# Choice of keys behind two modulation pieces in the first main turn; slots 2 and 3 change places from the gate stage on

**Trace summary.** How to read it: one execution, slowest core, us unless ns; L and a number is a source line. 1 busy time by engine, 2 the same in 40 slices (tenths; PEclk the granted TensorE clock), 3 DMA queues, 4 the chain that set the end, 5 groups by cost and what they waited for, 6 DMA issues and landing times.

```text
span 1983.4 us, 26579 instructions
## 1 busy us (share of the span) xinstructions
PE 1863.6 (94%) x9971; PEld 1093.8 (55%) x9971; DVE 689.6 (35%) x1341; ACT 420.5 (21%) x598; POOL 246.5 (12%) x125
## 2 busy tenths in 40 slices
PE   4599989999899999998699999999999999999995
PEld 0187678888899999797433333333333333333331
DVE  0011586686434434334542222222222222222223
ACT  1001111111332332433111211211112112112111
POOL 1000000000555555474000000000000000000000
PEclk7789999999899999999599999999999999999997
DMA  9934568784766766795489999999999999999991
GB/s 398 406 107 149 190 212 290 225 279 153 247 203 217 257 203 213 242 291 195 202 362 424 425 414 417 422 415 417 420 414 419 419 415 418 417 415 423 415 397 43
DMA packets 230585, 624.31 MB, mean 315 GB/s; under 512 B 10240, under 2 KB 186392, under 8 KB 187032
## 3 DMA queue, kind: packets, MB, share of 16 engines
q1 hardware_dynamic: 228784, 619.34, 81.8%
q10 hardware_dynamic: 1772, 4.59, 0.6%
HBM read 621.80 MB, written 2.10 MB: 315 GB/s over the span
## 4 chain that ended last, share of the span: by engine, by line
PE 86%; DMA 6%; DVE 5%; ACT 1%; issue 1%; DVEq 0%; SPq 0%; ACTq 0%
PE bank_A L1113 22%; PE bank_T L1099 11%; PE bank_A L760 11%; PE bank_L L1065 6%; PE bank_L L950 6%; DMA weight_slots<-in_w_ada 5%; PE bank_OM L1088 4%; PE bank_A L966 3%; PE bank_A L967 3%; PE bank_A L965 3%; PE bank_T L1088 3%; DVE ada_acc L1212 2%; PE bank_L L1074 2%; PE bank_A L1127 1%; PE bank_A L1019 1%
## 5 line engine op out<-in xcount | busy, mean ns | idle before, releaser
L1113 PE MATMUL bank_A<-weight_slots,region_m 128*64 128x512 f32 x2048 | 452.0, 594 | 1.2 <-ACT region_m L708 1.2
L1113 PEld LDWEIGHTS bank_A<-weight_slots,region_m 128*64 128x64 f32 x2048 | 144.2, 137 | 299.1 <-issue 299.1
L760 PE MATMUL bank_A<-region_a,weight_slots 128*128 128x256 f32 x1344 | 300.6, 385 | 2.3 <-DVE region_a L1240 2.3
L760 PEld LDWEIGHTS bank_A<-region_a,weight_slots 128*128 128x128 f32 x1344 | 258.0, 193 | 40.9 <-issue 5.7
L1099 PE MATMUL bank_T<-weight_slots,region_m 128*64 128x512 f32 x1024 | 232.3, 595 | 1.5 <-DVE region_m L1635 1.5
L1619 DVE TENSOR_TENSOR x_resid<-x_resid,bank_OM 128x512 f32<-128x512 f32 x130 | 83.5, 684 | 398.5 <-PE bank_OM L1088 398.5
L1212 DVE SCALAR_TENSOR_TENSOR ada_acc<-weight_slots,c_T,ada_acc 128x256 f32<-128x256 f32 x360 | 188.7, 524 | 12.9
L446 POOL TENSOR_TENSOR weights_low<-weight_slots,weights_high 128x1024 fp32r<-128x1024 f32 x64 | 157.7, 2474 | 200.7 <-ACT weights_high L592 198.9
L1639 DVE TENSOR_TENSOR region_m<-bank_T,probs_T 128x1024 f32<-128x1024 f32 x32 | 39.2, 1224 | 333.0 <-PE bank_T L1099 333.0
L965 PE MATMUL bank_A<-h_high,weights_high 128*128 128x256 f32 x512 | 147.8, 289 | 0.0
L966 PE MATMUL bank_A<-h_low,weights_high 128*128 128x256 f32 x512 | 144.8, 283 | 0.0
(11 more groups left out here) (290 smaller groups left out, 1831.6 us busy)
## 6 DMA issues: line engine op xcount, KB each, us to landing
weight_slots<-in_w_e_gate SPq DMA_DIRECT2D x128, 1024.0 KB, 9.4
weight_slots<-in_w_e_up SPq DMA_DIRECT2D x128, 1024.0 KB, 11.5
weight_slots<-in_w_e_down SPq DMA_DIRECT2D x64, 2048.0 KB, 9.1
weight_slots<-in_w_ada SPq DMA_DIRECT2D x48, 2048.0 KB, 9.5
weight_slots<-in_w_in SPq DMA_DIRECT2D x38, 2048.0 KB, 13.5
weight_slots<-in_w_o SPq DMA_DIRECT2D x8, 2048.0 KB, 11.1
weight_slots<-in_w_a_up SPq DMA_DIRECT2D x16, 512.0 KB, 4.1
weight_slots<-in_w_b_out SPq DMA_DIRECT2D x8, 1024.0 KB, 8.1
```

The lines of the kernel that those rows point to most:

```text
L760: last = mm(bank[name][:, 0:S], w[:, k, j * P:(j + 1) * P], hT[:, k, :], start=(k == 0), stop=(k == KC - 1))
L1113: last = mm(A0[g * TILE:(g + 1) * TILE, :], hsel[:, ks % HC, ks // HC, :], w[:, g, k, :], start=(ks == 0), stop=(ks == KC - 1), skip_group ...
```

**Old kernel.**

| what | before |
|---|---|
| median of 3 runs | 1980.43 us |
| lowest and highest | 1979.83 and 1983.59 us |
| the profiled execution's own time | 1985.24 us |
| its span in the profile | 1983.4 us |
| TensorE busy | 1863.6 us (94%) |
| VectorE busy | 689.6 us (35%) |
| ScalarE busy | 420.5 us (21%) |
| GpSimd busy | 246.5 us (12%) |
| mean granted clock of TensorE | 0.963 of full speed |

**Reference program.**

```python
mod = silu(c) @ w_ada + b_ada                  # six rows of 2048: shift, scale and gate, twice
h = rmsnorm(x, g_norm_mix) * (1 + sc1) + sh1
q, k, v, iq, ik, iw, bg, cg, xc, gate_a, gate_b = split(h @ w_in)
rel = relu(einsum(iq, ik) * 64 ** -0.5)        # scores of the keys, 16 index heads
score = where(causal, einsum(rel, iw * 16 ** -0.5), neg)
sel = top_k(score, 64)                         # choice of keys, for each query
o_a = attention of q over the chosen keys      # 16 heads of 64, 4 key/value heads
y_a = o_a @ w_a_up
y_b = (bg * short_conv(cg * xc, conv_w)) @ w_b_out
merged = sigmoid(gate_a) * y_a + sigmoid(gate_b) * y_b
x = x + g1 * (merged @ w_o)
# then a second norm, and 32 experts of width 512, two for each token
```

**Change tried.** On VectorE the first main turn is taken out of the loop. In it, the two modulation pieces of position 0 and the first row sum come first, then the choice of keys, then the masks. From the gate stage on, slots 2 and 3 change places: w_a_up and w_b_out go to slot 3, w_ada to slot 2, and in the out stage the two w_ada units go to slot 3 and then slot 2.

```diff
             # SyncE, gate stage
-                claim("w2", "gate", i)
+                claim("w3", "gate", i)
                 for q in (4, 0):
-                    sp.dma_start(slot_view(2, KC)[:, q:q + 4, :], a_up_v[:, q:q + 4, bass.ds(at, UNIT)])\
-                        .then_inc(slot_in["w2"], 16)
+                    sp.dma_start(slot_view(3, KC)[:, q:q + 4, :], a_up_v[:, q:q + 4, bass.ds(at, UNIT)])\
+                        .then_inc(slot_in["w3"], 16)
...
-                claim("w3", "gate", i)
-                sp.dma_start(slot_view(3, KC), ada_v[:, :, bass.ds(at, UNIT)]).then_inc(slot_in["w3"], 16)
+                claim("w2", "gate", i)
+                sp.dma_start(slot_view(2, KC), ada_v[:, :, bass.ds(at, UNIT)]).then_inc(slot_in["w2"], 16)
             # out stage, SyncE and TensorE
-                    claim(f"w{2 + b}", "out", i)
+                    claim(f"w{3 - b}", "out", i)
             # VectorE: the choice of keys is now a function, called in the first turn
-            enter("topk")
+            def choose():
...
-            with dve.Fori(0, KV) as i:
-                enter("main", i)
+            def main_run(i):
...
+                first = isinstance(i, int)
+                if first:
+                    enter("topk")
+                else:
+                    enter("main", i)
                 modulation(4, 0, "main", i, 0)
                 modulation(5, 1, "main", i, 0)
+                if first:
+
+                    mod_row(0, "main", i, 0, i * 512)
+                    choose()
                 masked(0)
                 masked(1)
-                mod_row(0, "main", i, 0, i * 512)
+                if not first:
+                    mod_row(0, "main", i, 0, i * 512)
                 mod_row(0, "main", i, 1, i * 512 + UNIT)
                 modulation(4, 0, "main", i, 1)
                 conv(0)
...
+            main_run(0)
+            with dve.Fori(1, KV) as i:
+                main_run(i)
```

More of the change, by code:

```diff
@@ L94 @@
 ]
-DMAS = {("gate", "w2"): 3, ("expert", "w0"): 2, ("expert", "w1"): 2, ("expert", "w2"): 2, ("expert", "w3"): 2}
+DMAS = {("gate", "w3"): 3, ("expert", "w0"): 2, ("expert", "w1"): 2, ("expert", "w2"): 2, ("expert", "w3"): 2}
 BUFFERS = ("qs0", "qs1", "rel0", "rel1", "cg0", "cg1", "pb0", "pb1", "pb2", "pb3", "pT0", "pT1", "vst", "sg0", "sg1")
@@ L348, in _ @@
                 at = sp.snap(i * UNIT)
-                claim("w2", "gate", i)
+                claim("w3", "gate", i)
                 for q in (4, 0):
-                    sp.dma_start(slot_view(2, KC)[:, q:q + 4, :], a_up_v[:, q:q + 4, bass.ds(at, UNIT)])\
-                        .then_inc(slot_in["w2"], 16)
-                sp.dma_start(slot_view(2, KC)[:, 8:16, :], b_out_v[:, :, bass.ds(at, UNIT)])\
-                    .then_inc(slot_in["w2"], 16)
+                    sp.dma_start(slot_view(3, KC)[:, q:q + 4, :], a_up_v[:, q:q + 4, bass.ds(at, UNIT)])\
+                        .then_inc(slot_in["w3"], 16)
+                sp.dma_start(slot_view(3, KC)[:, 8:16, :], b_out_v[:, :, bass.ds(at, UNIT)])\
+                    .then_inc(slot_in["w3"], 16)
                 gate_unit(1, COL_GB)
                 at = sp.snap(i * UNIT + 4 * D)
-                claim("w3", "gate", i)
-                sp.dma_start(slot_view(3, KC), ada_v[:, :, bass.ds(at, UNIT)]).then_inc(slot_in["w3"], 16)
+                claim("w2", "gate", i)
+                sp.dma_start(slot_view(2, KC), ada_v[:, :, bass.ds(at, UNIT)]).then_inc(slot_in["w2"], 16)
             with sp.Fori(0, 4) as i:
@@ L365, in _ @@
                     at = sp.snap(i * 512 + 5 * D + b * UNIT)
-                    claim(f"w{2 + b}", "out", i)
-                    sp.dma_start(slot_view(2 + b, KC), ada_v[:, :, bass.ds(at, UNIT)])\
-                        .then_inc(slot_in[f"w{2 + b}"], 16)
+                    claim(f"w{3 - b}", "out", i)
+                    sp.dma_start(slot_view(3 - b, KC), ada_v[:, :, bass.ds(at, UNIT)])\
+                        .then_inc(slot_in[f"w{3 - b}"], 16)
             sp.wait_ge(full["T1"], before("T1", "spread2"))
@@ L612, in gates @@
                         filled(act, "L1", "gate", i, 1)
-                        act.sem_inc(slot_free["w2"], 1)
+                        act.sem_inc(slot_free["w3"], 1)
                     if n < 2 or (n < 3 and more):
@@ L947, in branch @@
                     emptied(pe, name, "gate", i, j)
-                    w = unit(2)
+                    w = unit(3)
                     for q in range(8):
@@ L970, in gate_block @@
                     last.then_inc(full[f"A{b}"], 1)
-                slot(2, "gate", i)
+                slot(3, "gate", i)
                 for j in range(2):
@@ L981, in _ @@
                 mm(bank["M"][:, 0:P], ones[:, :], acc[:, 0, 0:P], start=True, stop=True)\
-                    .then_inc(slot_free["w3"], 1)
+                    .then_inc(slot_free["w2"], 1)
                 mm(bank["M"][:, P:UNIT], ones[:, :], acc[:, 0, P:UNIT], start=True, stop=True)\
@@ L1004, in _ @@
                     emptied(pe, "O", "out", i, b)
-                    slot(2 + b, "out", i)
+                    slot(3 - b, "out", i)
                     for k in range(KC):
@@ L1008, in _ @@
                         last = mm(bank["O"][rows, 0:UNIT], cT[:, 1, k:k + 1].to_broadcast([P, 32]),
-                                  unit(2 + b)[:, k, :], start=(k < 4), stop=(k >= KC - 4), skip_group_check=True)
+                                  unit(3 - b)[:, k, :], start=(k < 4), stop=(k >= KC - 4), skip_group_check=True)
                     last.then_inc(full["O"], 1)
@@ L1030, in _ @@
                     mm(bank["M"][:, 0:P], ones[:, :], acc[:, b, 0:P], start=True, stop=True)\
-                        .then_inc(slot_free[f"w{2 + b}"], 1)
+                        .then_inc(slot_free[f"w{3 - b}"], 1)
                     mm(bank["M"][:, P:UNIT], ones[:, :], acc[:, b, P:UNIT], start=True, stop=True)\
@@ L1282, in _ @@
                 leave("idx")
-            enter("topk")
-            for h in range(HALVES):
-                link(v.tensor_tensor(work[:, h, :], score[:, h, :], amask[:, h, :], ALU.add))
-            for r in range(TOPK // 8):
+            def choose():
                 for h in range(HALVES):
[L1290 to L1296, removed]
+                    link(v.tensor_tensor(work[:, h, :], score[:, h, :], amask[:, h, :], ALU.add))
+                for r in range(TOPK // 8):
+                    for h in range(HALVES):
+                        cur = work if r == 0 else score
+                        link(v.max(st[:, 8 + 8 * h:16 + 8 * h], cur[:, h, :]))
+                        link(v.match_replace(score[:, h, :], st[:, 8 + 8 * h:16 + 8 * h], cur[:, h, :], NEG))
+                for h in range(HALVES):
+                    link(v.tensor_tensor(work[:, h, :], work[:, h, :], score[:, h, :], ALU.is_equal))
+                    link(v.tensor_scalar(amask[:, h, :], work[:, h, :], NEG, None, ALU.mult))
             def modulation(n, b, phase, i, pos=None):
@@ L1373, in _ @@
                 mod_row(32, "main", i, 3, i * 512 + UNIT)
-                leave("main")
+                if first:
+                    assert place[1] == 38 + 72, place
+                else:
+                    leave("main")
+            main_run(0)
+            with dve.Fori(1, KV) as i:
+                main_run(i)
             for q in range(4):
@@ L1398, in _ @@
                 merge(0)
-                modulation(3, 0, "gate", i)
+                modulation(2, 0, "gate", i)
                 merge(1)
```

**Estimate beforehand.** Where the change acts, VectorE and TensorE were taken to bound the kernel in turn. The first main turn's +5.1 us and the gate stage's -3 us made +2 us on 1980.4: predicted 1982.5 us, range 1977.5 to 1986.5.

**Outcome.** Change in run time: +0.36%.

| what | before | after |
|---|---|---|
| median of 9 runs | 1981.05 us | 1988.51 us |
| lowest and highest | 1979.37 and 1986.38 us | 1986.83 and 1992.84 us |
| ratio of times | | 1.0036, 95% interval 1.0024 to 1.0047 |
| the profiled execution's own time | 1985.24 us | 1987.29 us |

What follows compares the result with a forecast made beforehand.

Steps and rivals of the forecast that it cites:

- The wait that goes in the first turn: First main turn, TensorE: the 7.39 us wait of the first column sums goes, but the third piece still ends last.
- The hole on VectorE: First main turn: VectorE waits 3.8 us for column sums instead of 0.92 us, so the third piece ends 2.9 us later.
- The restart at low clock: First main turn: TensorE restarts at a low clock after its waits, taken as 2.2 us.
- The turn's sum: First main turn: the later third piece and the low clock together cost +5.1 us.
- The gate stage: Early up weights bring the gate blocks to 507 to 508 us instead of 511.5 to 511.9 us.
- The term of -3 us: Gate stage: the gain from earlier gate blocks, less about 1 us of low clock, is -3 us.
- The strongest way to the other side: Gate stage gives back only 1 us, first turn costs its full 5.5 us: 1985 us; slower had chance 0.32.
- The sum: Whole kernel: +5.1 us for the first main turn and -3 us at the gate stage make +2 us.

**Why the prediction missed.**

The main cause: in the first main turn VectorE was made to add a row sum before the choice of keys. For a row sum TensorE has to sum the columns of a modulation piece first (the column sums), and it does that only behind its logits, the products of q and the keys. So VectorE stood idle for 3.51 us. The third modulation piece, which TensorE and everything behind it wait for, came later with it. With that one row sum moved behind the choice, and all else of the change kept, the kernel took 0.9999 of the time of before (0.9988 to 1.0010), against 1.0028 (1.0017 to 1.0038) for the full change beside it: 5.7 us. In the traces of these two the main turns differ by 5.0 us.

- **The wait that goes in the first turn is worth nothing.** The prediction held that the early column sums free TensorE from a 7.39 us wait but give it a lead that it can't use, since the third piece still ends last. That was right: TensorE gave the lead back in two waits of 5.07 and 7.26 us.
- **The hole on VectorE.** The prediction gave it 3.8 us, and a third piece 2.9 us later. Measured: 3.51 us, and the third column sum 2.4 us later, counted from the end of the stage ahead. Right in kind, 0.5 us too large.
- **The restart at low clock.** The prediction took 2.2 us for it and +5.1 us for the turn. The granted clock was 0.50 in the stall's end and full from 276 us on; the main turns cost +4.0 us in the trace, and the new order alone was timed at +4.2 us (+2.2 to +5.9). The turn's sum was too large by 1 us, about half of it in this term: 4.0 less the 2.4 us above leaves 1.6 us. The Trainium skill (TensorE: Matmul & The Clock Gate, Part 1: The HAM clock gate) has two clock states, 1.2 and 2.4 GHz, and a moment of return that varies from run to run; the granted clock of 0.50 and 1.00 here, and the 1.6 us ahead of the first turn and 1.5 us in the expert stage by which it set the two profiled executions apart, agree.
- **The gate stage: this step failed.** The prediction let the early up weights bring the gate blocks forward from 511.5 to 507 or 508 us and give back 3 us, with 1.5 to 2.5 us allowed for GpSimd's work beside VectorE's low part of h. In its place: the low part of h took 11.48 us instead of 7.15, 4.3 us more. The gate blocks began at 512.66 us, 1.3 us earlier than before when counted from the end of the main turns, where the forecast had about 4 us. TensorE then ran at half speed until about 518 us, which cost 2.3 us instead of the 1 us allowed. The trace has +1.1 us for this stage; the slot exchange alone was timed at +0.2 us (-1.8 to +2.0). The term of -3 us was really about 0 to +1.
- **Why that term was wrong.** The prediction saw the mechanism and sized it from a sum. The four pieces of h's low part took 7.15 us in all, but not alike: 1.2 to 1.6 us for three and 3.36 us for the one that met GpSimd. With all of GpSimd's pieces beside them, three of four are of the 3.36 us kind: three times 3.36 and one of 1.6 make 11.7 us, and 11.48 was measured. The highest duration, not the sum, was the row to go by. That the alternation took the gain was shown by holding GpSimd's third piece back until VectorE had finished: with the slots exchanged and that wait alone added, h's low part took 7.20 us, the gate blocks began at 505.65 us, and the kernel was faster than before by 3.0 us (ratio 0.9985, 0.9975 to 0.9995). This is the gain that was forecast. The Trainium skill (SBUF — State Buffer, Who interferes with whom) says that a VectorE instruction with two SBUF inputs contends with a GpSimd instruction that reads SBUF, and that the one of the two that comes later is blocked completely. The trace agrees: both engines' pieces read two operands from SBUF, and in the kernel before the one of VectorE's that began at 500.05 us, behind one of GpSimd's, took 3.36 us instead of 1.21, until 1.1 us after GpSimd's had ended.
- **The strongest way to the other side had the right mechanism.** It said that h's low part and GpSimd's pieces take turns so fully that the gate stage gives back only 1 us, and named 1985 us. They did, and it gave back nothing. The time was 1988.51 us, beyond the range's end at 1986.5.
- **The sum.** With the measured terms it is +4.0 and +1.1, +5.1 us in the trace, 1986 us. Timed were +7.1 (+4.8 to +9.3) and later +5.5 us (+3.4 to +7.5). The parts alone were timed at +4.2 and +0.2 us. In the traces of the parts alone the same two stretches have +3.0 and 0.0 us, as the gate stage took 1.0 us less than before where VectorE had the new order and the slots were as before. So either the exchange costs up to 2 us more on top of the new order than alone, or the moments at which the clock came back differed between these single executions; that stays open. So do the up to 2 us between the trace and the first timing.

**What to carry to other kernels.**

On an engine that works through one program in order, an item that waits for another engine must not stand ahead of long work that waits for nothing: look up when the other engine gets to it, not only whether its input is ready. When a load comes earlier, list what else it lets start, and size an overlap of VectorE and GpSimd by the one piece in the trace that already met the other engine, not by the mean. A wait of TensorE that is taken away only counts up to the next thing that ends late; here two waits of about 7.4 us and one of 2.2 us went, and three of 5.1 to 7.3 us came.

**What the runs showed of the hardware.**

- VectorE and GpSimd, both on 128x1024 elementwise work with two operands in SBUF, took turns, their pieces ending one after the other by turns: each piece took about 3.3 us on either engine beside the other, where VectorE's took 1.21 us and GpSimd's 2.35 us without it. 3.3 us is nearly the sum of the two (3.56 us), so 0.3 us a pair is won by running them together.
- The granted clock can fall after the work has returned: TensorE was idle from 256.9 us, still had 1.00 in 260 to 262 us, began again at 261.95 us, and had 0.53 from 262 to 264 us. The four logits products took 3.65 us there instead of 1.88.
- Executions of the same instructions stood up to 3.3 us apart before the changed part was reached: the last score product began between 219.0 and 222.3 us in the eight profiles, that of the kernel before among them. Differences of this size are read only from stretches that are counted from their own start.
